# A decoder trunk on eight cores: the pooling means and the pooling maps' products placed between the score tiles of the last head group

**Trace summary.** One profiled execution on the slowest core, in us unless ns is written; L12 is line 12 of the kernel. 1 busy time (PEld: TensorE's weight loads), 2 busy tenths in 40 slices (PEclk: granted clock), 3 DMA queues, 4 the chain that ended last, 5 costly groups with the idle time before them and its releaser, 6 DMA issues.

```text
span 1032.4 us, 16524 instructions; the slowest of 8 cores (1024.1 to 1032.4 us)
## 1 busy us (share of the span) xinstructions
PE 964.0 (93%) x5498; PEld 510.7 (49%) x5498; DVE 596.4 (58%) x826; ACT 354.0 (34%) x623; POOL 57.8 (6%) x65
## 2 busy tenths in 40 slices
PE   1767899999998899999999999999999999999997
PEld 1334687657785544444444434444444444444443
DVE  3456515568676644444456735748384757566487
ACT  4355427854575622222222422030303021211343
POOL 2040020010100100000000100000000000000000
PEclk9989999999998899999999999999999999999999
DMA  9555533150421496012067770040505050500034
GB/s 229 160 143 163 103 62 43 23 78 5 58 32 22 60 254 75 1 21 38 4 152 168 111 121 1 8 75 1 82 1 82 1 83 1 82 1 1 13 152 163
DMA packets 64016, 74.13 MB, mean 72 GB/s; under 512 B 19904, under 2 KB 48704, under 8 KB 63936
## 3 DMA queue, kind: packets, MB, share of 16 engines
q0 software_dynamic: 36704, 32.18, 22.3%
q1 hardware_dynamic: 27232, 40.90, 13.3%
HBM read 92.67 MB, written 8.39 MB: 98 GB/s over the span
## 4 chain that ended last, share of the span: by engine, by line
PE 85%; DMA 5%; DVE 4%; ACT 3%; issue 3%; DVEq 0%; ACTq 0%; SPq 0%; POOLq 0%
PE psf L399 62%; PE psf L443 8%; PE psf L447 6%; PE psf L454 3%; DMA arena<-arena 2%; DMA arena<-w_in 2%; ACT arena L718 1%; PE psf L477 1%; DVE arena L861 1%; PE psf L525 1%; DMA arena<-xh 1%; PE psf L468 1%; PE psf L519 1%; PE psf L557 1%; DVE arena L931 1%
## 5 line engine op out<-in xcount | busy, mean ns | idle before, releaser
L399 PE MATMUL psf<-arena 128*128 128x512 bf16 x3072 | 665.1, 380 | 2.2 <-DMA arena<-arena 2.2
L399 PEld LDWEIGHTS psf<-arena 128*128 128x128 bf16 x3072 | 300.8, 98 | 366.1 <-issue 5.3
L990 DVE SCALAR_TENSOR_TENSOR arena<-psf,arena 128x512 f32<-128x512 f32 x224 | 166.8, 750 | 30.7 <-PE psf L399 12.3
L820 ACT ACTIVATE arena<-psf 128x512 f32<-128x512 f32 x128 | 76.4, 597 | 312.4 <-PE psf L399 312.4
L978 DVE SCALAR_TENSOR_TENSOR arena<-psf,arena 128x512 bf16<-128x512 f32 x128 | 88.5, 692 | 138.7 <-ACT arena L820 138.6
L443 PE MATMUL psf<-arena 128*128 128x512 bf16 (+1 forms) x480 | 119.0, 389 | 16.5 <-DVE arena L868 9.7
L948 DVE TENSOR_TENSOR arena<-psf,arena 128x512 f32<-128x512 f32 x64 | 44.3, 692 | 97.2 <-PE psf L399 97.2
L782 ACT ACTIVATE arena<-arena 128x512 bf16<-128x512 f32 (+1 forms) x98 | 60.2, 620 | 64.3 <-DVE arena L911 35.3
L805 ACT ACTIVATE arena<-psf 128x512 f32<-128x512 f32 x64 | 38.1, 597 | 123.5 <-PE psf L399 123.5
L443 PEld LDWEIGHTS psf<-arena 128*128 128x128 bf16 x480 | 46.1, 101 | 63.0 <-issue 24.5
L447 PE MATMUL psf<-arena 128*128 128x256 bf16 x552 | 65.9, 273 | 0.0
(11 more groups left out here) (69 smaller groups left out, 506.4 us busy)
## 6 DMA issues: line engine op xcount, KB each, us to landing
arena<-xh SPq DMA_DIRECT2D x48, 512.0 KB, 8.3
arena<-w_m POOLq DMA_DIRECT2D x16, 1024.0 KB, 14.8
arena<-w_in POOLq DMA_DIRECT2D x20, 512.0 KB, 8.2
y<-arena SPq DMA_DIRECT2D x16, 512.0 KB, 2.7
arena<-w_out POOLq DMA_DIRECT2D x1, 2048.0 KB, 24.9
arena<-btab SPq DMA_DIRECT2D x3, 512.0 KB, 3.8
arena<-w_po POOLq DMA_DIRECT2D x4, 384.0 KB, 7.2
arena<-gmix_b SPq DMA_DIRECT2D x1, 512.0 KB, 6.9
```

Of the source, the lines that this page charges most:

```text
L399: inst = pe.matmul(o, lhsT=l, rhs=r, start=i == 0, stop=i == len(pairs) - 1)
L820: act.activation(out=rtmp[no % 2], in_=w512(ps), func=AF.Relu).then_inc(relu_done, 1)
L990: dve.scalar_tensor_tensor(out=hbuf[s][:, hs], in0=w512(full(dve, key)), scalar=r2[:, s:s + 1], in1=hbuf[s][:, hs], op0=ALU.mult, op1=ALU. ...
```

**Old kernel.**

| what | value |
|---|---|
| time, median of 3 runs | 1032.92 us (1031.91 to 1033.01) |
| the profiled execution: its time, its span | 1034.1 us, 1032.4 us |
| spans of the 8 cores | 1024.1 to 1032.4 us |
| granted TensorE clock of the cores, mean | 0.983 to 0.991 of full speed |
| busy: TensorE, VectorE, ScalarE | 964.0 us (93%), 596.4 us (58%), 354.0 us (34%) |
| share of TensorE in the chain that ended last | 85% |

**Task.**

```python
def reference(x, ...):
    u = _rmsnorm(h, norm_mix_g)
    z = einsum('bsd,dn->bsn', u, w_in)
    q, k, v, pz, ga, gp = split(z, offs)         # widths 768, 768, 768, 768, 1024, 1024
    a = _attention_branch(q, k, v)               # 3 head groups, (window, dilation) = (128,1), (512,4), (2048,16)
    p = _pool_branch(pz, w_pool_grp, pool_scale)
    merged = sigmoid(ga) * (a @ w_att_out) + sigmoid(gp) * (p @ w_pool_out)
    h = h + merged @ w_out
    m = _rmsnorm(h, norm_mlp_g)
    h = h + square(relu(m @ w_mlp_in)) @ w_mlp_out
    return _rmsnorm(h, norm_final_g)

def _pool_branch(pz, w_grp, scale):
    # four channel groups of 192, windows of 2, 4, 8, 16 positions
    c0 = cumsum of pz over the positions, with a zero in front
    pooled[g] = (c0[t + 1] - c0[max(t + 1 - w, 0)]) / min(t + 1, w) - pz[g]
    return (pooled[g] @ w_grp[g]) * scale
```

**Patch.** The means become chains of their own, `pool`, of 5 matmuls each (10 where a tile has channels of two groups), and stand in the table beside head group 0. The order there is: `pz` of the first third of the columns; `pz` of the second third mixed with the means of the first and the transposes; `pz` of the last third mixed with the means of the second and half of the maps' products; the means of the last third mixed with the other half of the products. In the means, a block's matmul now covers 144 columns, the block's own 128 and the first 16 of the next block; one of 16 columns is left at the head of each tile. The means use the three banks of the other chains, and are evicted by VectorE and ScalarE in the turn of those. Buffers move: `pzk` becomes two alternating halves plus reuse, `pooled` six pieces, and the tables are loaded by four DMAs. The loads of the residual input (`hbuf`) wait for the last means and products.

```diff
+    if kind == "pool":
+        return (10 if key[1] % 3 == 1 else 5), 150
...
+def merged(*lists):
+    out = [((2 * i + 1) / (2 * len(one)), n, key) for n, one in enumerate(lists) for i, key in enumerate(one)]
+    return [key for _, _, key in sorted(out)]
+def pz_chains(cb):
+    return [("pz", cb, b, min(b + 2, 17)) for b in range(0, 17, 2)]
+def pool_tiles(cb):
+    return [("pool", 2 * cb + i, q0) for q0 in range(4) for i in range(2)]
+def wc_chains(lo, hi):
+    return [("wc", m, half) for m in range(lo, hi) for half in range(2)]
...
-    0: ([("pz", cb, b, min(b + 2, 17)) for cb in range(3) for b in range(0, 17, 2)] + [("gt", 0), ("gt", 1)]
-        + [("wc", m, half) for m in range(6) for half in range(2)]),
+    0: (pz_chains(0) + merged(pz_chains(1), pool_tiles(0), [("gt", 0), ("gt", 1)])
+        + merged(pz_chains(2), pool_tiles(1), wc_chains(0, 3)) + merged(pool_tiles(2), wc_chains(3, 6))),
...
-    for q0 in range(4):
-        for ch in range(6):
-            B.take(("pool", ch, q0), ALLB, "act" if ch % 2 else "dve")
...
-        pzk = V(180, 17 * 1536, BF16, "p (b n) -> p b n", n=768)
+        pzk = [V(180 + 8.5 * (cb % 2), 17 * 512, BF16, "p (b n) -> p b n", n=256) for cb in range(3)]
-        pooled = V(56, 24 * KB, BF16, "p (m t) -> p m t", m=6)
+        pooled = [V(o, 4 * KB, BF16) for o in (197, 201, 56, 60, 188.5, 192.5)]
...
+                    elif kind == "pool":
+                        _, ch, q0 = key
+                        g, _, row, rows = CH_PARTS[ch][i // 5]
+                        q = i % 5 - 1
+                        bl = 1 + q0 * 4 + q
+                        if i == 0:
+                            if ch % 2 == 0 and q0 == 0:
+                                pe.wait_ge(ptab_in, 64)
+                            emptied(pe, [k for k in BESIDE[0] if k[0] == "pz" and k[1] == ch // 2 and k[2] <= bl + 4 and k[3] > bl])
+                        c0 = ch % 2 * 128 + row
+                        if q < 0:
+                            o, tab = 0, ptab[:, g, 128:144]
+                        else:
+                            o, tab = q * 128, (ptab0 if bl == 1 else ptab)[:, g, 0:144 if q < 3 else 128]
+                        inst = pe.matmul(ps[row:row + rows, o:o + tab.shape[-1]], lhsT=pzk[ch // 2][:, bl, c0:c0 + rows], rhs=tab,
+                                         start=q < 0, stop=q == 3, skip_group_check=True)
...
-            pe.wait_ge(ptab_in, 32)
-            emptied(pe, [k for k in BESIDE[0] if k[0] == "pz"])
-            for q0 in range(4):
-                for ch in range(6):
-                    key = ("pool", ch, q0)
-                    ps = claim(pe, key)
-                    for q in range(4):
-                        bl = 1 + q0 * 4 + q
-                        for g, _, row, rows in CH_PARTS[ch]:
-                            c0 = ch * 128 + row
-                            pe.matmul(ps[row:row + rows, q * 128:(q + 1) * 128], lhsT=pzk[:, bl, c0:c0 + rows],
-                                      rhs=ptab0[:, g, :] if bl == 1 else ptab[:, g, 1, :], start=True, stop=False)
-                            inst = pe.matmul(ps[row:row + rows, q * 128:q * 128 + 16], lhsT=pzk[:, bl - 1, c0:c0 + rows],
-                                             rhs=ptab[:, g, 0, 0:16], start=False, stop=True)
-                    inst.then_inc(ps_full[at[key][0]], 1)
...
-            act.wait_ge(at_done, 16)
-            for q0 in range(4):
-                for ch in range(1, 6, 2):
-                    key = ("pool", ch, q0)
-                    act.activation(out=pooled[:, ch, q0 * 512:(q0 + 1) * 512], in_=w512(full(act, key)),
-                                   func=AF.Copy).then_inc(ps_done[at[key][0]], 1)
+            emptied(act, out_tiles(0, 7))
...
-            for q0 in range(4):
-                for ch in range(0, 6, 2):
-                    key = ("pool", ch, q0)
-                    dve.tensor_copy(out=pooled[:, ch, q0 * 512:(q0 + 1) * 512], in_=w512(full(dve, key))).then_inc(ps_done[at[key][0]], 1)
...
-            for q0 in range(4):
-                for ch in range(6):
-                    full(sp, ("pool", ch, q0))
+            emptied(sp, [("s", 0, n) for n in range(len(TILES[0]))])
+            for key in pool_tiles(2) + wc_chains(3, 6):
+                full(sp, key)
```

More of the change, by code:

```diff
@@ L174 @@
 PIECES = {gi: pieces_of(gi) for gi in (2, 1, 0)}
+assert all(key not in pool_tiles(1) for slot in range(17) for key, _, _ in PIECES[0][slot])
 def units_in(gi, slot):
@@ L309, in build @@
         aT = V(128, 8 * KB, BF16, "p (c t) -> p c t", c=2)
-        pzk = V(180, 17 * 1536, BF16, "p (b n) -> p b n", n=768)
+        pzk = [V(180 + 8.5 * (cb % 2), 17 * 512, BF16, "p (b n) -> p b n", n=256) for cb in range(3)]
         grp = V(136, 3 * KB, BF16, "p (g k n) -> p g k n", g=4, k=2)
         grpT = V(139, 3 * KB, BF16, "p (g k n) -> p g k n", g=4, k=2)
-        ptab = V(142, 2 * KB, BF16, "p (g r t) -> p g r t", g=4, r=2)
-        ptab0 = V(94, 1 * KB, BF16, "p (g t) -> p g t", g=4)
+        ptab = V(142, 1152, BF16, "p (g t) -> p g t", g=4)
+        ptab0 = V(94, 1152, BF16, "p (g t) -> p g t", g=4)
         Wc = V(100, 12 * KB, BF16, "p (m n) -> p m n", m=6)
-        pooled = V(56, 24 * KB, BF16, "p (m t) -> p m t", m=6)
+        pooled = [V(o, 4 * KB, BF16) for o in (197, 201, 56, 60, 188.5, 192.5)]
         wat = V(96, 4 * KB, BF16, "p (k n) -> p k n", k=2)
@@ L322, in build @@
         wo = V(112, 16 * KB, BF16, "p (k n) -> p k n", k=8)
-        hbuf = [V(176 + 4 * s if s < 7 else 56 + 4 * (s - 7), 4 * KB) for s in range(16)]
+        H_AT = (176, 180, 184, 64, 68, 72, 76, 188, 192, 196, 200, 56, 60, 80, 84, 88)
+        hbuf = [V(o, 4 * KB) for o in H_AT]
         gmlp_b, gfin_b = V(136, 4 * KB), V(140, 4 * KB)
@@ L505, in pe_program @@
                             pe.wait_ge(uthl_done, 1)
-                        if first == 0 and key == ("wc", 0, 0):
+                        if first == 0 and key == wc_chains(0, 3)[0]:
                             emptied(pe, [("gt", 0), ("gt", 1)])
@@ L613, in pe_program @@
                         if T == 0:
-                            emptied(pe, [("wc", m, half) for m in range(6) for half in range(2)])
-                    dense(pe, ("po", j, T), [(Wc[:, m, es_], pooled[:, m, ts]) for m in range(6)])
+                            emptied(pe, wc_chains(0, 6))
+                    dense(pe, ("po", j, T), [(Wc[:, m, es_], pooled[m][:, ts]) for m in range(6)])
             pe.wait_ge(wo_in, 16)
@@ L685, in targets @@
                 n = b1 - b0
-                return [(slice(0, 128), pzk[:, b0:b1, cb * 256:(cb + 1) * 256],
+                return [(slice(0, 128), pzk[cb][:, b0:b1, :],
                          lambda ps: ps[:, 0:256 * n].rearrange("p (b n) -> p b n", b=n))]
+            if kind == "pool":
+                _, ch, q0 = key
+                return [(slice(0, 128), pooled[ch][:, q0 * 512:(q0 + 1) * 512], w512)]
             if kind == "wc":
@@ L1081, in pool_program @@
             pool.dma_start(out=grp[0:96], in_=w_grp_v).then_inc(grp_in, 16)
-            pool.dma_start(out=ptab, in_=ptab_d.rearrange("p (g r t) -> p g r t", g=4, r=2)).then_inc(ptab_in, 16)
-            pool.dma_start(out=ptab0, in_=ptab0_d.rearrange("p (g t) -> p g t", g=4)).then_inc(ptab_in, 16)
+            tabs = ptab_d.rearrange("p (g r t) -> p g r t", g=4, r=2)
+            pool.dma_start(out=ptab[:, :, 0:128], in_=tabs[:, :, 1, :]).then_inc(ptab_in, 16)
+            pool.dma_start(out=ptab[:, :, 128:144], in_=tabs[:, :, 0, 0:16]).then_inc(ptab_in, 16)
+            pool.dma_start(out=ptab0[:, :, 0:128], in_=ptab0_d.rearrange("p (g t) -> p g t", g=4)).then_inc(ptab_in, 16)
+            pool.dma_start(out=ptab0[:, :, 128:144], in_=tabs[:, :, 0, 0:16]).then_inc(ptab_in, 16)
             for i in range(12, len(W_ORDER)):
```

**Estimate beforehand.** TensorE was taken to bound the stage until about 325 us, something else from there to 347. Half the hole back, 5 us, plus 1 us fewer matmuls, minus 0.5 us waiting: 5.5 off 1032.9 gives 1027.4 us, 8 in 10 between 1022.5 and 1032.5.

**Effect.** Change in run time: +1.1%.

The changed kernel takes 1044.59 us against 1032.41 us before: 1.011 times the time, with a 95% interval of 1.0088 to 1.0132, so 9 to 14 us slower. The spans of its eight cores run from 1029.9 to 1042.8 us, wider apart than before.

A forecast was written before the change was run, and what follows sets the result against it.

The forecast's parts named there:

- The step that TensorE bounds the stage until about 325 us: Stage before the closing stretch: TensorE sets the pace, busy for all ten microseconds of 295 to 305 us.
- The step that some 11 us are lost between 325 and 347 us: Closing stretch: 10.9 us of full-speed work in 22 us, short product chains needing evictions through three banks; 5 us come back.
- the one on the evictions: Middle of the stage: 24 added evictions, 12 on VectorE at 0.68 us, 12 on ScalarE at 0.58, make slower pieces.
- The term for fewer matmuls, 1 us: Means stretch: matmuls fall from 256 to 160, leaving 9 to 10 us of TensorE time, about 1 us saved.
- The term of 0.5 us: After the stage: waiting for gate weights, 0.5 us taken off the gain.
- The strongest way to a loss: VectorE bounds the stage and first gate weights come late: 8 us more stalls, 1035 us; any slower result had 0.09.

**Why the prediction was wrong.**

Forecast were 1027.4 us and a gain of 5.5 us; measured were 1044.6 us and a loss of 12 us.

The main cause: the 24 tiles of the means, put between the score tiles, are short chains in three shared PSUM banks. VectorE and ScalarE each have a run of 2.6 us in 8 of the 36 slots, when a unit is worked off, and a chain's eviction stands behind it. TensorE fills the three banks and idles for 1.7 to 2.4 us, five times on each core, and behind 26 of these 40 waits of the eight cores it got half its clock within four microseconds. With the products mixed and the new form of the means' matmuls, but the means left in their old place and buffers, the kernel took 1025.7 us, 0.9938 of before; with the means moved 1.0110. So the placement costs 1.72%, 18 us (14 to 21 by the intervals). A fourth bank for the chains took the changed kernel to 1030.2 us, and spreading the two runs over the next slots, with three banks, took it to 1031.4 us. Each makes good the loss against the kernel before, neither the whole price: 5 and 6 us are still missing to the kernel whose means stay where they were.

In what follows, "stage" is the time from the first matmul of the pooling projections to the first gate matmul: 90.4 us before, 100.7 us after (means of the eight cores).

- The step that TensorE bounds the stage until about 325 us was nearly right for the kernel before: it was busy for 56.6 of the 58.4 us up to there on the slowest core. What I didn't see is why: nearly every chain there was a projection, 16 matmuls in 1.75 us, so that three banks held up to 5 us of work (an estimate, three times 1.75 us). A tile of the means with five matmuls is 0.27 us of TensorE (from 353.18 to 353.45 us in one case of the changed kernel's trace) and takes a bank just the same.
- The step that some 11 us are lost between 325 and 347 us, by short product chains in three banks, and that half may come back by filling the hole with the means, was about right in its size and wrong in its reason and its means. The granted clock of a window counts the idle time at 1.00, so the loss in these rows is 5.8 us of idle time and 3.0 + 0.8 + 2.5 + 0.5 = 6.8 us of clock, 12.6 us rather than 11. And more than half of the idle time is a single wait of 3.55 us, on every core: the first product reads the transposed maps, and ScalarE copies these only then. Banks are not what it waits for: with a fourth one in the kernel before, it is still 3.4 us. Moving the transposes and half of the products forward, alone, removed it and took 3.8 us off. The means were not needed for that and opened holes elsewhere: the stage's idle time went from 9.2 to 14.6 us and its loss of clock from 5.3 to 7.8 us.
- The step that failed is the one on the evictions: "the middle of the stage gets slower pieces". I named the 24 evictions by their busy time, saw VectorE busy for 8.5 of 10 us, and put nothing into the sum for TensorE's waits in the middle of the stage. Neither engine was used up: in the changed kernel, on its slowest core, VectorE was busy for at most 68% of any window of 25 us or so, and for 74% of the busiest 10 us. With evictions of 16 instead of 512 columns, only 3.3 us came back. The price was in the order, in how long a bank waits for its eviction, and no term of the sum held it: it came to the 18 us above. I had even named the three banks and the order as the reason for the closing stretch's holes, and then didn't ask what the same reason does to short chains in the middle.
- The term for fewer matmuls, 1 us, was too large: in its old place the new form took 10.0 instead of 10.5 us, and the kernel's time stayed the same (ratio 1.0005, 0.9994 to 1.0015).
- The term of 0.5 us was for gate weights that come late. No load was late: in front of the first gate matmul TensorE waited for VectorE's last additions, 1.1 us on core 2 and 0.9 to 1.3 us on the eight cores. So the size was not far off and the cause was another.
- The strongest way to a loss, VectorE bounding the stage and late gate weights, 1035 us, had the right sign, and VectorE's part in it, but by a full VectorE and late weights. Both were wrong as causes, and the measured time was 10 us longer still.

The Trainium skill, Perfetto Trace Analysis, section Optimization Strategy (under Identifying the Most-Contended Engine), says that where the busiest engine changes over time, interleaving the regimes may help. The runs bear out the "may": mixing transposes and products into the projections gave 3.8 us, mixing the means cost 18. The same section says that a gap that repeats can mean that there is too little room for the next tile; the trace agrees, with gaps of 1.7 to 2.4 us at slots where units are worked off, and the fourth bank took 13 us off, though three gaps of 1.8 to 2.1 us stayed.

What stays open: the spreading of the two runs was not tried on the kernel before, so that its gain isn't split between the change's loss and what it would give anywhere; for the banks that control exists (13 us against 6). With four banks the changed kernel is still 0.41%, 4 us, slower than the kernel before with four. And 2.4 us of the stage's growth, in which TensorE counts as busy, are not explained; with both runs spread they are still there (busy time less clock loss is 78.3 us in the changed kernel, 78.4 with both spread, 75.9 before).

**What to carry to other kernels.**

Before you put short matmul chains between other work, hold the TensorE time of the chains that fit in their banks against the longest run of work that stands ahead of an eviction on the evicting engines, not the busy share of these engines. Price a wait with the clock it can cost as well: the same wait of 2.25 us cost 1.7 us more on one core here and nothing more on another. If the chains must go in, first break up the long runs on the evicting engines or give the chains one more bank, and measure it against leaving the chains where they are, which was faster here than either remedy. And before you fill a hole, ask what its longest wait is for: here it was for data that could be made earlier.

**What the runs showed of the hardware that was not expected.**

An idle time of 2.25 us of TensorE could be followed by a lower clock: on core 2 the granted clock stood at 1.00 while it idled, then at 0.50 for two whole microseconds of busy time, and was back at 1.00 within 3.4 us. The length of the wait alone didn't decide it. In the same execution the same wait halved the clock on cores 2, 4 and 6 and left it at 1.00 on the other five. With four banks the waits of 2.0 and 2.1 us left it at 1.00 on three cores, and with both runs spread waits of only 1.2 us were followed by a fall on three cores. Fewer and shorter waits made falls rarer: 26 behind the changed kernel's 40 long waits, 6 behind the 24 with four banks, none behind the 8 with both runs spread. There TensorE idles for 10.7 us in the stage, more than the 9.2 before the change, yet loses 1.1 us by the clock instead of 5.3. The Trainium skill, TensorE: Matmul & The Clock Gate, section "A second HAM failure mode: psum-queue depth-cycling" (HAM is its name for what sets the clock gate), tells of a kernel that cycles through PSUM banks, where "the PE micro-idles between MM groups frequently enough that HAM oscillates"; this trace agrees, with the clock going between 1.00 and 0.50 behind 26 of the 40 long waits.
